# Cores 4 to 7: the own rows' projections inside the out-projection loop, with their tile in third place

### What is the reference?

```python
# layer A, all tokens of the stream up to the own tile
x = x + o @ w_out_a                           # "out-projection", 1024x1024
kv = rmsnorm(x, norm_kv) @ w_dkv              # 1024 x (256 + 64)
ckv, kpe = rmsnorm(kv[:, :256], norm_ckv), rope(kv[:, 256:])
# layer B, own rows only
cq, g = split(rmsnorm(x, norm_b) @ w_in_b, [384])      # 384 + 1024 columns
q = rmsnorm(cq, norm_cq) @ w_uq               # 8 heads x (128 + 64), the 64 rotated
s = (q_nope @ w_uk.T) @ ckv.T + q_rope @ kpe.T         # 8 heads, latent form
o = softmax(s) @ ckv @ w_uv * silu(g)
y = rmsnorm(x + o @ w_out_b, norm_f)
```

### What was edited?

On cores 4 to 7 (`role.shared`, `lead` in the code) the out-projection takes the tiles in the order 0, 1, 7, 2, 3, 4, 5, 6. The 58 weight blocks of `project_own` and of the queries are loaded and split in batches inside the loop, through a ring of eight slots, and their products run between and behind the parts of the tiles 3 to 7 of that order (`between`, `behind`), with two gate products in the last tile. The keys of all eight tiles are turned in one row at the end of that block, through two banks. The blocks `project_own` and `prepare_latent` are gone on these cores; `w_uv` and `w_out_b` are loaded at the start of `latent_heads`, where the early split of `w_out_b` moves from unit 0 to unit 1. The outputs of the out-projection of the loop have two banks in place of four from the third tile on. The other cores keep their work. ScalarE and VectorE have `between`, `behind` and `last_tile` in the same places as TensorE; they are cut here, but for the order of ScalarE.

```diff
+    ORDER = [0, 1, N - 1, *range(2, N - 1)] if lead else list(range(N))
...
+        OWN0 = FIRST + 3 * KC
+        RING = KC
+        BLOCKS = ([("cq", k) for k in range(KC)] + [("rope", n) for n in range(6)] + [("nope", n) for n in range(12)]
+                  + [("g0", k) for k in range(KC)] + [("uk", h) for h in range(HEADS)] + [("g1", k) for k in range(KC)] + [("g2", k) for k in range(KC)])
+        BATCH = {("late", 2): (0, 8), ("late", 3): (8, 16), ("late", 4): (16, 22), ("mid", 5): (22, 26), ("late", 5): (26, 34),
+                 ("mid", 6): (34, 38), ("late", 6): (38, 42), ("mid", 7): (42, 46), ("tail", 0): (46, 50), ("tail", 1): (50, 58)}
+        AT = {part: BLOCKS.index((part, 0)) for part in ("cq", "rope", "nope", "g0", "uk", "g1", "g2")}
+
...
+        def y_before(t, j):
+
+            if lead and t >= 2:
+                return [(t - 1, j)] if t >= 3 else [(0, j)]
+            return [(t - 2, j)] if t >= 2 else []
+
         def y_bank(t, j):
 
+            if lead and t >= 2:
+                return (pj[:, 1, :], sc[:, 0, :])[j]
             return (pj[:, 1, :], sc[:, 0, :], pj[:, 0, :], sc[:, 1, :])[(2 * t + j) % 4]
...
+                if lead:
+                    sp.dma_start(gcq, dram["norm_cq"]).then_inc(gcq_loaded, 16)
                 for t in range(N):
+                    for n in batch("mid", t):
+                        load_item(n)
                     for n in late_items(t):
                         load_item(n)
                     if t + 2 < N:
                         sp.wait_ge(turned, at[("o", t, 1)] + 1)
-                        load_heads(sp, t + 2)
-                    if x1_rows(t) is not None:
+                        load_heads(sp, t + 2, ORDER[t + 2])
+                    if x1_rows(ORDER[t]) is not None:
                         sp.wait_ge(added, 2 * (t + 1))
-                        sp.dma_start(x1_rows(t), x1[:, t % 2, :]).then_inc(x1_stored[t % 2], 16)
+                        sp.dma_start(x1_rows(ORDER[t]), x1[:, t % 2, :]).then_inc(x1_stored[t % 2], 16)
                     if t + 2 < N:
                         load_x1(t + 2)
                     if t >= 1:
                         store_latents(t - 1)
+                for part in range(2):
+                    for n in batch("tail", part):
+                        load_item(n)
                 store_latents(N - 1)
...
+            def own_product(out, stat, q, cols, first, last):
+
+                pe.wait_ge(w_split, OWN0 + q + 1)
+                high, low = own_slot(q)
+                matmul3(pe, out, stat, (high[:, cols], low[:, cols]), first, last).then_inc(own_used, 1)
+
...
+            def between(t):
+
+                if t == 4:
+                    pe.wait_ge(cqn_ready, 1)
+                    turn_own(lambda j: cqn[:, j * P:(j + 1) * P], 0, range(3)).then_inc(cq_turned, 1)
+                if t == 5:
+                    pe.wait_ge(q_mul, 1)
+                    own_queries("nope", bank_q, range(6))
+                if t == 6:
+                    pe.wait_ge(qn_copied, 2)
+                    pe.wait_ge(qn_lo, 1)
+                    turn_own(lambda j: qn[:, j * P:(j + 1) * P], 0, range(4, HEADS)).then_inc(qn_turned, 1)
+                    pe.wait_ge(q_roped, 1)
+                    turn_own(lambda j: turned_q[:, j * P:(j + 1) * P], 256, range(HEADS)).then_inc(qr_turned, 1)
+                    gates(0, bank_g, range(KC))
+                if t == 7:
+                    pe.wait_ge(qn_lo, 2)
+                    pe.wait_ge(qr_lo, 1)
+                    for h in range(HEADS):
+                        pe.wait_ge(w_split, OWN0 + AT["uk"] + h + 1)
+                        high, low = own_slot(AT["uk"] + h)
+                        for k in range(2):
+                            c0 = k * 256 + h * R
+                            half = slice(k * P, (k + 1) * P)
+                            last = matmul3(pe, bank_q[:, c0:c0 + R], (high[:, half], low[:, half]), (lead.qn[0][:, h, :], lead.qn[1][:, h, :]), True, True)
+                        last.then_inc(own_used, 1)
+
+            def behind(t):
+
+                if t == 3:
+                    pe.wait_ge(own_copied, 2)
+                    pe.wait_ge(added, 4)
+                    for k in range(KC):
+                        own_product(bank_q[0:R, 0:QL], (yown[0][:, k, :], yown[1][:, k, :]), k, slice(0, QL), k == 0, k == KC - 1)
+                if t == 4:
+                    pe.wait_ge(cq_lo, 1)
+                    own_queries("rope", bank_q, range(6))
+                if t == 5:
+                    pe.wait_ge(qn_copied, 1)
+                    turn_own(lambda j: qn[:, j * P:(j + 1) * P], 0, range(0, 4)).then_inc(qn_turned, 1)
+                    own_queries("nope", bank_g, range(6, 12))
+
...
+            def turn_keys(p):
+                pe.wait_ge(k_lo, p + 1)
+                if p < 2:
+                    pe.wait_ge(added, 2 * N)
+                else:
+                    pe.wait_ge(kt_lo, p - 1)
+                t, bank = ORDER[p], key_banks[p % 2]
+                pe.wait_ge(ckv_ready, p + 1)
+                for k in range(2):
+                    pe.transpose(bank[:, k * P:(k + 1) * P], ckv[:, t, k * P:(k + 1) * P], ident)
+                for k in range(2):
+                    last = pe.transpose(bank[:, (2 + k) * P:(3 + k) * P], f32(lead.kdup[:, p % 4, k, :]), ident)
+                last.then_inc(k_turned, 1)
+
+            def last_tile():
+
+                pe.wait_ge(g_ready, 1)
+                gates(1, bank_g, range(0, 4))
+                latent(N - 1)
+                gates(1, bank_g, range(4, KC))
+                pe.wait_ge(lat_lo, 1)
+                gates(2, bank_q, range(KC))
+                for p in range(N):
+                    turn_keys(p)
...
                         turn("x", t - 1, 1)
+                    if lead:
+                        between(t)
                     out(t, 1, range(0, 4))
                     if t + 1 < N and not (fill and t == 0):
...
                         latent(t - 1)
+                    if lead:
+                        behind(t)
                 turn("x", N - 1, 0)
                 turn("x", N - 1, 1)
-                latent(N - 1)
+                if lead:
+                    last_tile()
+                else:
+                    latent(N - 1)
 
...
+                if lead and n - OWN0 >= RING:
+                    act.wait_ge(own_used, n - OWN0 - RING + 1)
+                if lead and n - OWN0 == AT["rope"]:
+                    act.wait_ge(gcq_loaded, 16)
                 if k < KC:
...
+            def last_tile():
+
+                hi("x", N - 1, 0)
+                hi("x", N - 1, 1)
+                for n in batch("tail", 0):
+                    split_item(n)
+                square_latent(N - 1)
+                for n in batch("tail", 1):
+                    split_item(n)
+                tanh_gates(1, bank_g)
+                tanh_gates(2, bank_q)
+                for p in range(N):
+                    keep_keys(p)
...
@@ -756,10 +1030,16 @@
                                        accum_out=x_ssq[:, t, j:j + 1]).then_inc(x_squared, 1)
                     if t == 0:
                         act.wait_ge(gains_loaded, 16)
+                    if lead and t >= 2:
+                        square_latent(t - 1)
+                        behind(t)
                     for n in late_items(t):
                         split_item(n)
-                    if t >= 1:
+                    if t == 1 or (t >= 2 and not lead):
                         square_latent(t - 1)
+                if lead:
+                    last_tile()
+                    return
                 hi("x", N - 1, 0)
                 hi("x", N - 1, 1)
                 square_latent(N - 1)
...
+            if unfinished:
+                sp.dma_start(uv[:], dram["w_uv"].rearrange("(k p) n -> p k n", p=P)).then_inc(uv_loaded, 16)
+                for j in range(2):
+                    sp.dma_start(ahead[2][:, j, :, :], dram["w_out_b"][:, j * 512:(j + 1) * 512].rearrange("(k p) n -> p k n", p=P)
+                                 ).then_inc(whole_loaded, 16)
+                for stores, value in unfinished[1]:
+                    wait(sp, stores, value)
+                sp.wait_ge(whole_loaded, 32)
             sp.wait_ge(og_ready, U)
...
+                if unfinished:
+                    pe.wait_ge(uv_loaded, 16)
...
+                    act.wait_ge(whole_loaded, 32)
                 for n in items_in(u):
...
                                        (oin, o_loaded, load_heads),
                                        lambda t: dram["x"][rows(role.tiles[t]), :], dram["w_out_a"], wide, None, KC, x1_rows, xT,
                                        (dram["w_b"][:, 0:KVL + ROPE], w_b, gains, gains_src), None, ident, consts)
-                if OWNED == 1:
+                if OWNED == 1 and not lead:
                     gate = far(layer, "gate_b", [P, OWNED, D], F32)
```

(103 more changed lines are left out.)

227 lines of the change are left out of this document (196 added, 31 removed).

### What did one profiled run look like?

The page is one execution under the profiler, slowest core; times in us unless marked ns, Lnnn a source line. Parts: engine busy times, 40 slices in busy tenths (PEclk is TensorE's granted clock), DMA queues, the critical chain, the costliest instruction groups (busy, mean ns, idle before and its releaser), DMA issues. The chain is left out here.

```text
span 844.7 us, 12657 instructions; the slowest of 8 cores (665.1 to 844.7 us)
## 1 busy us (share of the span) xinstructions
PE 766.2 (91%) x4004; PEld 625.6 (74%) x4004; DVE 512.7 (61%) x1250; ACT 454.7 (54%) x1300; POOL 256.1 (30%) x530
## 2 busy tenths in 40 slices
PE   2699999999999999999999999997899999656786
PEld 2478888888888888888888888886678888523563
DVE  2588767757767766776776776774534333246514
ACT  3577656666656565765666665664423222246423
POOL 0244434444434434443434443442101101100000
PEclk9899999999999999999999999998999999789799
DMA  6843111111111111111110111221822410265401
GB/s 176 260 132 94 38 47 37 50 32 48 38 33 47 49 38 46 34 38 47 47 39 32 47 39 43 65 60 59 256 79 69 123 40 16 85 219 157 168 0 38
DMA packets 53452, 62.62 MB, mean 74 GB/s; under 512 B 5824, under 2 KB 37568, under 8 KB 53376
## 3 DMA queue, kind: packets, MB, share of 16 engines
q1 hardware_dynamic: 53088, 61.19, 23.7%
q10 hardware_dynamic: 288, 0.52, 0.2%
HBM read 55.63 MB, written 6.06 MB: 73 GB/s over the span
## 5 line engine op out<-in xcount | busy, mean ns | idle before, releaser
L112 PE MATMUL core_a_pj<-core_wide_h,core_a_store 128*128 128x512 f32 x576 | 240.7, 418 | 15.1 <-DVE core_wide_l L862 13.8
L114 PE MATMUL core_a_pj<-core_wide_h,core_a_store 128*128 128x512 f32 x576 | 229.1, 398 | 0.0
L113 PE MATMUL core_a_pj<-core_wide_l,core_a_store 128*128 128x512 f32 x576 | 228.7, 397 | 0.0
L112 PEld LDWEIGHTS core_a_pj<-core_wide_h,core_a_store 128*128 128x128 f32 x576 | 110.2, 191 | 35.7 <-DVE core_a_store L872 15.2
L788 ACT ACTIVATE core_a_p<-core_a_sc,core_a_nmax 128x256 f32<-128x256 f32 (+7 forms) x128 | 94.7, 741 | 73.8 <-DVE core_a_nmax L960 70.4
L114 PEld LDWEIGHTS core_a_pj<-core_wide_h,core_a_store 128*128 128x128 f32 x576 | 109.5, 190 | 26.1
L113 PEld LDWEIGHTS core_a_pj<-core_wide_l,core_a_store 128*128 128x128 f32 x576 | 110.3, 192 | 19.8
L774 ACT ACTIVATE core_a_aT<-core_a_tr 128x512 f32<-128x512 f32 (+2 forms) x96 | 47.2, 492 | 108.5 <-PE core_a_tr L541 108.4
L1067 POOL TENSOR_TENSOR core_a_roped<-core_a_xcos,core_a_xsin 128x128 f32<-128x128 f32 x128 | 83.1, 668 | 72.9 <-DVE core_a_xsin L1009 72.9
L960 DVE TENSOR_REDUCE core_a_nmax<-core_a_sc 128x1 f32<-128x256 f32 (+7 forms) x128 | 97.0, 758 | 4.4
L556 PE MATMUL core_a_o<-core_a_v,core_a_aT 128*128 128x128 f32 x576 | 76.4, 278 | 0.8 <-ACT core_a_aT L774 0.7
(11 more groups left out here) (220 smaller groups left out, 1316.7 us busy)
## 6 DMA issues: line engine op xcount, KB each, us to landing
raw<-in_w_in_a SPq DMA_DIRECT2D x62, 256.0 KB, 2.8
raw<-in_w_b SPq DMA_DIRECT2D x24, 192.0 KB, 4.2
core_oin<-in_x SPq DMA_DIRECT2D x8, 512.0 KB, 6.0
scratch_o<-core_a_og SPq DMA_DIRECT2D x64, 64.0 KB, 1.5
raw<-in_w_out_a SPq DMA_DIRECT2D x16, 256.0 KB, 4.3
core_oin<-scratch_o SPq DMA_DIRECT2D x8, 512.0 KB, 5.4
core_a_p<-in_x SPq DMA_DIRECT2D x8, 512.0 KB, 4.1
core_w_out_b<-in_w_out_b SPq DMA_DIRECT2D x2, 2048.0 KB, 17.3
```

The source lines that it names most:

```text
L112: pe.matmul(out, stat[0], mov[0], start=first, stop=False)
L113: pe.matmul(out, stat[0], mov[1], start=False, stop=False)
L114: return pe.matmul(out, stat[1], mov[0], start=False, stop=last)
```

### How fast was the old version?

| what | value |
|---|---|
| time, median of 3 (lowest to highest) | 846.08 us (844.19 to 849.36) |
| the profiled execution's own time | 846.51 us |
| span of its slowest core, core 7 | 844.7 us |
| spans of cores 4, 5, 6 | 837.4, 840.3, 835.3 us |
| spans of cores 0, 1, 2, 3 | 665.1, 704.3, 815.6, 799.1 us |
| core 7 busy: PE, weight loads, DVE, ACT, POOL | 766.2, 625.6, 512.7, 454.7, 256.1 us |

### What happened to the run time?

| | before | after |
|---|---|---|
| time, median of 20 executions (lowest to highest) | 846.71 us (843.65 to 866.62) | 842.75 us (839.28 to 845.46) |
| span of the profiled execution | 844.7 us | 840.7 us |
| spans of cores 4, 5, 6, 7 | 837.4, 840.3, 835.3, 844.7 us | 828.8, 839.0, 833.3, 840.7 us |

The account below looks back on a forecast made before the run. TensorE was taken to bound core 7's loop, with nothing bounding the 80.4 us behind it. Of that, 63 us return in loop and tail and 11 us in `latent_heads`: a 6 us gain, 840 us, between 827 and 855.

Parts of the forecast that it names:

- That cores 4 to 7 set the time: Whole kernel: cores 4 to 7 are slowest, core 2 next at 815.6 us, so their gains down to there are seen.
- That TensorE bounds the loop: Out-projection loop, core 7: TensorE busy for all 95.6 us, VectorE 33.9 us, ScalarE 26.9 us.
- Its first part: Loop: 150 mostly narrower matmuls and 19 transposes come in, about 22 us of TensorE time.
- The second part: Loop: weight splits before the next tile's turns, and head and row loads queued behind weight loads, stall an estimated 10 us.
- The tail: Behind the loop: last norm, gates, last latents and eight key turns through two banks take about 31 us, against 14.9 us.
- Loop and tail together: Moved work in the loop plus the tail needs 63 us in place of 80.4 us.
- The late load of `w_out_b`: In `latent_heads`: unit 1's exponential waits for load, splits and maximum, comes 11 us later; stage 40 in place of 29.3 us.
- The sum: Whole kernel: 80.4 - 63 - 11, a gain of 6 us.
- The chances: Whole kernel: faster by over 1% 0.42, within 1% 0.36, slower by over 1% 0.22.
- The way to the other side: Loop: queue and split batches stall TensorE 5 us in each of five tiles; loop and tail 78 us, time 855 us.

### Why was the prediction right: 840 us forecast, 842.75 us measured?

The main cause of the small gain is that nearly all of the two removed stages came back. On the slowest core they took 65.5 us; 31.6 us came back in the loop, 14.9 us in the tail behind it, and 15.2 us in `latent_heads`, so 4.0 us were left, and the time went from 846.71 to 842.75 us (ratio 0.9954, 0.9939 to 0.9968). The two large items were tested by a change to each. With the splits of `w_out_b` moved out from in front of the second exponential, and nothing left out, the kernel took 826.48 us, 16.3 us less. With one matmul of three in the products of the own rows it took 827.36 us, 15.4 us less, and the loop was 14.7 us shorter; what the other third and the transposes cost is read from the traces. The items are those of core 7 in one execution; the growth of `latent_heads` by 15.2 us is the largest of the four, as it was 12.1, 12.8 and 13.2 us on cores 4, 5 and 6.

- That cores 4 to 7 set the time, with core 2 at 815.6 us as the next, held: core 2 took 814.6 us after, and the slowest was core 7 with 840.7 us.
- That TensorE bounds the loop, so that work moved into it costs its own time there, held. The loop had 95.6 us of TensorE work in 95.6 us and then took 127.2 us. Two of three matmuls in the moved products taken out, with the same weight loads and splits, made it 112.5 us.
- The loop was put at 22 us of matmuls and 10 us of stalls, together 32; it grew by 31.6 us. Its first part was right: TensorE is busy for 122.7 us in place of 95.6, and without the 4.8 us of low clock below that is 22.3 us more. The second part was named wrongly, and that the sum is right to 0.4 us is luck. It was to be the splits and the queue of loads. The queue gave 4.5 us of waits for rows on core 7 (2.2 to 2.6 us on the three others), which vanished when these rows were loaded ahead of the weights; this part of the loop was then 4.2 us shorter on core 7 and 2.0 to 3.6 us on the others. On core 7 TensorE waits for nothing else in the loop, so the splits stall it nowhere. The other part was not foreseen: 48 matmuls of 32 columns stand in a row, and some 3 us into them the clock fell to half, for 10 us. These matmuls took 7.7 us (731.07 to 738.73 us) where their distance at the full clock, 0.111 us, makes 5.3 us, and the twelve wide ones behind them 5.3 us in place of the 2.9 us that the next twelve of the tile take at full clock. That is 4.8 us.
- The tail was put at 31 us where 14.9 stood; it took 29.8 us. With the last twelve weight blocks neither loaded nor split, the key turns ended 5.7 us earlier after the loop, and the kernel took 835.55 us. Whether TensorE's work counts there stays open: with two of three of the products' matmuls taken out the tail was 29.1 us, but at a clock of 0.78 in place of 0.94. The rest of it, the norm of the last tile, its latents and eight key turns of about 1 us, was read from the trace and not tested alone.
- Loop and tail together were put at 63 us in place of 80.4 us. On the same stretch, 620 us to the start of `latent_heads` less the 95.6 us of the old loop, they took 127.2 - 95.6 + 29.8 = 61.4 us.
- The late load of `w_out_b` was put at 11 us, and the mechanism was right: it is the wait for it, in front of the maximum and the exponential of unit 1, and not the traffic. The size was short. The stage took 44.5 us and not 40, 15.2 us more than before. The exponential of unit 1 came 14.0 us later and not 11. The load was whole 19.0 us into the stage and not 16: the 17.3 us that the prediction built on are the median of two halves, and the wait is for the last of them. Another 1.1 us are the first sixteen products with the latents, which took 6.5 us where they took 5.4 before. The clock of the stage was 0.77 in place of 0.89, and they come right after TensorE had stood still for 17.6 us. When the splits waited only for the half that they read, they started 4.4 us earlier and the stage was 4.3 us shorter, one for one; that kernel took 839.37 us (ratio 0.9886, 0.9849 to 0.9923).
- The sum was 80.4 - 63 - 11 = 6 us and is 80.4 - 61.4 - 15.2 = 4 us, with 0.2 us from the last stage. The mis-sized term is the late load.
- The chances named faster by over 1% as the likeliest outcome, with 0.42. What came is 0.5% faster, in the class within 1% that had 0.36 and in which the forecast of 840 us lay as well.
- The way to the other side, stalls of 5 us in each of five tiles, did not come: in the loop from 620 us on TensorE has no wait over 2.6 us.

### What carries over to other kernels?

Work that is moved from a slack stage into one where its engine is always busy is paid there in full, as the 22.3 us of TensorE here; what it saves is only the waits that it had in the old place, so the price is the engine's own time and not the free time of the others. When a stage is removed, look for the loads that it had hidden: here 4 MB of weights lost their cover, and a split that was cheap as long as its data lay ready became a 12.5 us wait in front of the softmax because it kept its early place on an in-order engine. Put such a split where the engine is idle anyway and where its data has surely come: here that alone was worth 16.3 us, four times what the whole change had brought.

### What did the runs show of the hardware?

TensorE's clock fell although its records show it busy. After the change core 7 has 48 matmuls of 32 columns in a row, each with a weight load of its own. The rows give TensorE as busy for all 2.00 us from 732 to 734 us, with 20 matmuls that start 0.111 us apart, and for all 2.00 us from 734 to 736 us, with 12 that start 0.213 us apart, and between the two the granted clock goes from 0.98 to 0.50, that is from 2.4 to 1.2 GHz. The same happened on each of cores 4 to 7 in all five kernels that have the burst whole, and the low clock lasted about 3, 7 or 10 us. With twelve wide matmuls between two halves of the burst it fell on three of the four cores and for about 3 us, and with a burst of 16 on none. That the burst is what lowers it is read from these traces; why it does is open. The Trainium skill, on the page "TensorE: Matmul & The Clock Gate", Part 1, says that the clock has these two levels and follows how busy the array was of late; the levels agree with the rows here, and what the rows add is that a busy share of 100% in the records didn't keep the upper one.

A matmul of 32 columns is not cheap by its columns: with a weight load of 128x128 before each one, their starts are 0.111 us apart at the full clock, where those of 320 columns, with the same weight load, are 0.146 us apart (both on core 7 after the change).
